# One-hot rows made behind the activations, list matmuls behind the down product, in a one-core MoE layer kernel

## Chip, cores and metric

One core of one Trainium2 chip runs the whole layer as one program. The metric is the time of one execution on the device in microseconds (us): median of three runs, with the lowest and highest. Engines: TensorE (PE for its matmuls, PEld for its weight loads), VectorE (DVE), ScalarE (ACT), GpSimd (POOL) and SyncE (SP, which issues the weight transfers).

## What is computed

A layer over 1024 tokens of width 1024: a gated mixer (recurrence and spatial gating), then a mixture of 32 experts, of which each token takes 4. The change lies in the expert part, which the reference computes over sorted rows:

```python
gu = xb @ w_gu[e] + b_gu[e]                 # 1024 -> 2048
g, lin = jnp.split(gu, 2, axis=-1)
g = jnp.minimum(g, SWIGLU_LIMIT)
lin = jnp.clip(lin, -SWIGLU_LIMIT, SWIGLU_LIMIT)
act = g * jax.nn.sigmoid(SWIGLU_ALPHA * g) * (lin + 1.0)
return act @ w_down[e] + b_down[e]          # 1024 -> 1024
...
out = zeros.at[row_tok].add(ys * row_gate)  # back to the tokens
```

## The kernel before

The dense part fills the first 440 us or so. Then the work of the experts is cut into **units** of 32 rows and **items** of 1 to 4 units of one expert; an expert with more than 128 rows has several items. There are 47 items with 143 units in this run. All five engines run the same loop over items `g`, each with its own instruction stream and tied to the others by semaphores only.

**TensorE**, per item. `gate_and_linear` multiplies 32 rows with the gate and linear weights: contraction tiles k = 0 to 3 of all units first (half 0), then k = 4 to 7 of all units (half 1). `units_down` goes through the units from the highest to unit 0. After it, `down_of(g)` multiplies the activations with the down weights, unit by unit in the same order. The PSUM banks of `down` are two, 4 + u % 2, so a `down` waits for VectorE to have drained the one before the last: `dn_drained` is the semaphore, and its count starts two ahead (`SPARE`). It is thus the third `down` of an item that waits for the result of the item's first.

Two small groups of matmuls prepare later items. `make_list(n)` (L1171, 8 matmuls of 6 columns) multiplies a one-hot matrix with the token table `cur6` into bank 6 and gives the tokens of an item; `repeat_rows(n)` (L1183, 4 matmuls) spreads the copied list over the partitions into bank 7. Before the change `make_list(g + 5)` stands between gate/linear and down, and `repeat_rows(g + 5)` behind down. `signal` is one tiny matmul (L1269) that only increments a semaphore.

Weights come in 12 chunks of 1 MB for each expert: 0 to 7 gate and linear, 8 to 11 down. Each chunk has one place in SBUF only. SyncE waits on `freed[q]` until the last item of the expert has used chunk q, and then issues the load of the next expert's chunk q, in the order of q (after chunk 3 it issues eight small transfers of biases). `freed[0]` to `freed[5]` are incremented by the matmuls of unit 0, which is the last in order; `freed[6]`, `freed[7]` by the first two matmuls of `make_list`, `freed[8]` to `freed[10]` by `down` of unit 0 and `freed[11]` by the first matmul of `repeat_rows`.

**VectorE**, per item: three values of the item's table are read into registers; `block_rows(g + 1)` transposes the gathered rows of the next item (L1802); `make_onehot(g + 3)` reads two more values, copies `cur6` (L1784) and compares slots with ranks (L1794); `rows_here(g + 4)` copies the repeated rows out of PSUM (L1670); `make_idx(g + 2)` (L1675 to L1679) and `make_gates(g + 2)` (L1685, L1686) make gather indices and gates. Then for each unit `activate` (L1849 to L1864), whose last instruction is a transpose that lets TensorE's `down` of that unit start. Then `read_list(g + 5)` (L1665), a copy of the gates `gate_cur` (L1881), and for each unit `result` (L1871, L1874), whose first instruction drains the down bank. VectorE takes its instructions in the order written.

**GpSimd**: when `make_idx(g + 2)` is done it gathers the rows of item g + 2 with four indirect transfers (L682); then it scatters the results of item g, one indirect transfer that adds for each unit (L693). **ScalarE** scales the transposed rows of the next item (L879, half 0 after `freed[3]`, half 1 after `freed[7]`) and makes the sigmoids (L889).

Of the kernel before, what the change touches and what calls it, by code (L numbers as in the profile page):

```python
# [23 lines left out]
KT = D // P  # L24
# [133 lines left out]
def build(nc, ins, out):  # L158
# [9 lines left out]
    with ExitStack() as ctx:  # L168
# [3 lines left out]
        def sem(name):  # L172
            return ctx.enter_context(nc.semaphore(name))
# [195 lines left out]
        freed = [sem(f"freed{q}") for q in range(CHUNKS)]  # L369
# [557 lines left out]
        def _(pe):  # L927
# [276 lines left out]
            def gate_and_linear(u, half, first=False, between=None):  # L1204

                for k in range(4 * half, 4 * half + 4):
                    pe.wait_ge(w_arrived[k], SEMW if first else arrived)
                    rhs = gu_slab(k).rearrange("p (a n) -> p a n", a=2)
                    for j in range(4):
                        last = pe.matmul(psum[32 * j:32 * j + 32, u, :].rearrange("p (a n) -> p a n", a=2),  # L1210
                                         izT[:, k, u * UNIT:(u + 1) * UNIT], rhs[:, :, 256 * j:256 * j + 256],
                                         start=(k == 0), stop=(k == KT - 1), skip_group_check=True)
                    if u == 0 and k < KT - 2 and not first:
                        last.then_inc(freed[k], 1)
                    if between is not None:
                        between(k % 4)
                if half == 1 and not first:
                    last.then_inc(gu_made, 1)
# [48 lines left out]
            def signal(sem_):  # L1267

                pe.matmul(psum[0:1, 5, 0:8], ident_b[:, 0:1], ident_b[:, 0:8], start=True, stop=True,  # L1269
                          skip_group_check=True).then_inc(sem_, 1)  # L1270
# [32 lines left out]
            by_units(pe, units, 2, first_2b)  # L1303
            repeat_rows(4)
            by_units(pe, units, 1, first_1b)
            signal(freed[4])
            signal(freed[5])
            signal(gu_made)
            last_item = pe.snap(total - 1)

            def gate_and_linear_of(g):

                pe.wait_ge(z_made[0], g + 1)
                units_down(pe, units, lambda u: gate_and_linear(u, 0))
                pe.wait_ge(z_made[1], g + 1)
                units_down(pe, units, lambda u: gate_and_linear(
                    u, 1, between=lambda k: load_word(g + 1, k) if k < 2 and u == 0 else None))

            def down_of(g):

                make_list(g + 5, release=(freed[6], freed[7]))
                units_down(pe, units, down)
                repeat_rows(g + 5, release=(freed[11],))

            with pe.Fori(0, last_item) as g:
                down_of(g)
# [6 lines left out]
        def _(dve):  # L1333
# [328 lines left out]
            def read_list(n):  # L1662

                dve.wait_ge(list_made, n)
                dve.tensor_copy(lst_b, psum[:, 6, 0:6]).then_inc(list_read, 1)  # L1665
# [159 lines left out]
            with dve.Fori(0, total) as g:  # L1825
                count_ = [0]

                def step(ins_):

                    count_[0] += 1  # L1830
                    ins_.then_inc(dve_chain, 1)
                    dve.wait_ge(dve_chain, g * STEPS + (base + count_[0]))

                units = dve.to_reg(item_value(dve, IT_UNITS, g, 1, UMAX))
                prior = item_value(dve, IT_BEFORE, g, 0, MAX_UNITS)
                place = item_value(dve, IT_PLACE, g, 0, NE - 1)
                bias_at = dve.snap((place % 2) * BIAS)
                block_rows(g + 1)
                make_onehot(g + 3)
                rows_here(g + 4, step)  # L1840
                make_idx(g + 2, step)
                make_gates(g + 2, step)

                def activate(u):

                    dve.reg_add(made, made, 1)
                    gate_u, lin_u = gate_sb[:, u % 2, :], lin_sb[:, u % 2, :]
                    dve.wait_ge(gu_made, made)
                    dve.tensor_tensor(gate_u, psum[:, u, 0:256], bias_rows[:, bass.ds(bias_at, 256)], ALU.add  # L1849
                                      ).then_inc(gate_biased, 1)  # L1850
                    dve.scalar_tensor_tensor(out=lin_u, in0=psum[:, u, 256:512], scalar=1.0,
                                             in1=bias_rows[:, bass.ds(bias_at + 256, 256)], op0=ALU.add, op1=ALU.add
                                             ).then_inc(lin_biased, 1)
                    dve.wait_ge(gate_biased, made)
                    dve.tensor_scalar(gate_u, gate_u, LIMIT, None, ALU.min).then_inc(gate_made, 1)  # L1855
                    dve.wait_ge(lin_biased, made)
                    dve.tensor_scalar(lin_u, lin_u, LIMIT + 1.0, 1.0 - LIMIT, ALU.min, ALU.max).then_inc(lin_made, 1)
                    dve.wait_ge(lin_made, made)
                    dve.wait_ge(sig_made, made)
                    dve.tensor_tensor(gsig_sb[:, u % 2, :], gate_u, sig_sb[:, u % 2, :], ALU.mult).then_inc(gsig_made, 1)  # L1860
                    dve.wait_ge(gsig_made, made)
                    dve.tensor_tensor(act_sb[:, u % 2, :], lin_u, gsig_sb[:, u % 2, :], ALU.mult).then_inc(act_made, 1)  # L1862
                    dve.wait_ge(act_made, made)
                    dve.transpose(actT[:, u, :, :], act_sb[:, u % 2, :].rearrange("p (n k) -> p k n", k=KT)).then_inc(at_made, 1)  # L1864

                def result(u):

                    dve.reg_add(results, results, 1)
                    dve.reg_add(drained, drained, 1)
                    dve.wait_ge(dn_made, results)  # L1870
                    dve.tensor_tensor(y_sb[:, u, :], psum[:, 4 + u % 2, 0:256],  # L1871
                                      bias_rows[:, bass.ds(bias_at + 512, 256)], ALU.add).then_inc(dn_drained, 1)
                    dve.wait_ge(dn_drained, drained)
                    dve.scalar_tensor_tensor(out=y_sb[:, u, :], in0=y_sb[:, u, :], scalar=gate_cur[:, u:u + 1],  # L1874
                                             in1=g2_rows[:, :], op0=ALU.mult, op1=ALU.mult).then_inc(y_made, 1)

                dve.wait_ge(bias_in, place * (8 * SEMW) + 8 * SEMW)
                dve.sem_inc(may_start, 1)
                units_down(dve, units, activate)
                read_list(g + 5)  # L1880
                step(dve.tensor_copy(gate_cur, gate_of[:, bass.ds(g * UMAX, UMAX)]))  # L1881
                dve.wait_ge(acc_out, prior * SEMW + SEMW * TT)
                dve.sem_inc(may_start, 1)
                units_down(dve, units, result)
                assert count_[0] == STEPS

            dve.wait_ge(fing_in, SEMW)
# [30 lines left out]
```

## Time and profile before

| | us |
|---|---|
| median of 3 runs | 2081.16 (2080.45 to 2083.56) |
| the profiled execution, its own time | 2070.52 |
| its span, first to last instruction | 2068.8 |
| TensorE matmuls busy | 1935.1 (94% of the span) |
| VectorE busy | 996.9 (48%) |
| GpSimd busy | 504.3 (24%) |
| ScalarE busy | 352.7 (17%) |
| mean granted TensorE clock | 0.979 of full speed |

The span begins with the first instruction and ends with the last; the execution's own time is 1.7 us longer. The profiled execution was 10.6 us shorter than the median of the three timed runs. A row of the trace gives the start in us from the span's start, the length in us, engine, line, operation, and in brackets how long the engine sat idle before it and what ended that. Lines are those of the kernel before.

### The profile page before, as it was taken

The numbers are of one execution on the slowest core, as the hardware profiler recorded it, in microseconds if no ns is written. First come the engines' busy times: TensorE is split into PE (matmuls) and PEld (weight loads), VectorE is DVE, ScalarE is ACT, GpSimd is POOL, SyncE is SP. The second block draws the span as 40 slices with busy tenths as digits, with TensorE's granted clock in tenths as the row PEclk, the third lists the DMA queues.
The fourth block names the chain that finished last, engine by engine and source line by source line (L and its number), as shares of the span: only waits on it lengthen the run. The fifth ranks groups of instructions, "written<-read, shape, count | busy, mean of one in ns | idle before, by whom it ended". The sixth has DMA issues, their size and how long they took to land.

```text
span 2068.8 us, 53221 instructions
## 1 busy us (share of the span) xinstructions
PE 1935.1 (94%) x20256; PEld 804.0 (39%) x20257; DVE 996.9 (48%) x2268; ACT 352.7 (17%) x727; POOL 504.3 (24%) x536
## 2 busy tenths in 40 slices
PE   3999989978999999999999999999999999999994
PEld 3444444533333333334343343334333343344332
DVE  7656636354444435344444344444444454444434
ACT  3243221321110101111111111111111111110012
POOL 1100022132222222323232322333323233222221
PEclk9999999989999999999999999999999999999997
DMA  9233306332771864949596979889798797999975
GB/s 371 82 142 122 122 0 208 138 138 88 264 291 27 323 230 124 394 158 363 188 351 210 394 254 353 323 283 385 288 379 307 279 387 280 395 388 350 343 286 183
DMA packets 128956, 527.19 MB, mean 255 GB/s; under 512 B 17184, under 2 KB 47920, under 8 KB 79760
## 3 DMA queue, kind: packets, MB, share of 16 engines
q1 hardware_dynamic: 95152, 470.33, 58.7%
q0 software_dynamic: 33568, 56.29, 11.8%
q8 instruction: 19, 0.31, 0.1%
q14 instruction: 25, 0.20, 0.0%
q10 hardware_dynamic: 192, 0.06, 0.0%
HBM read 494.22 MB, written 32.38 MB: 255 GB/s over the span
## 4 chain that ended last, share of the span: by engine, by line
PE 80%; DMA 13%; DVE 3%; SPq 1%; issue 1%; ACT 1%; POOL 1%; DVEq 0%; ACTq 0%; POOLq 0%
PE psum L1210 40%; PE psum L1230 21%; DMA big<-in_exp_w_gu_dram 10%; PE psum L968 8%; PE psum L1127 5%; PE psum L1064 2%; DMA big<-in_exp_w_down_dram 2%; DVE gacc L1368 1%; PE psum L996 1%; PE psum L1171 1%; DVE r L1892 0%; SPq L491 0%; PE psum L985 0%; SPq L501 0%; DMA big<-in_w_out_dram 0%
## 5 line engine op out<-in xcount | busy, mean ns | idle before, releaser
L1210 PE MATMUL psum<-big,r 128*32 128x512 f32 x9152 | 1007.0, 598 | 34.0 <-DMA big<-in_exp_w_gu_dram 26.6
L1210 PEld LDWEIGHTS psum<-big,r 128*32 128x32 f32 x9152 | 290.9, 111 | 703.3 <-issue 648.7
L1230 PE MATMUL psum<-big,r 128*32 128x256 f32 x9152 | 512.0, 384 | 15.3 <-DVE r L1864 14.2
L693 POOL DMA_INDIRECT acc_rows<-r,scatter_idx x143 | 227.0, 1587 | 824.7 <-DVE r L1874 792.7
L1230 PEld LDWEIGHTS psum<-big,r 128*32 128x32 f32 x9152 | 295.3, 111 | 210.5 <-DVE r L1864 14.5
L879 ACT ACTIVATE r<-r,shift 128x128 f32<-128x128 f32 x376 | 154.2, 481 | 906.7 <-PE psum L1210 851.7
L1849 DVE TENSOR_TENSOR r<-psum,r 128x256 f32<-128x256 f32 x143 | 60.6, 424 | 362.3 <-PE psum L1210 359.6
L682 POOL DMA_INDIRECT r<-hs_rows,gather_idx x192 | 190.8, 994 | 86.4 <-issue 45.1
L1871 DVE TENSOR_TENSOR r<-psum,r 128x256 f32<-128x256 f32 x143 | 60.7, 425 | 279.8 <-PE psum L1230 279.8
L968 PE MATMUL psum<-r,big 128*128 128x512 f32 x384 | 166.3, 593 | 1.1 <-DVE r L1397 1.1
L1802 DVE STREAM_TRANSPOSE r<-r 128x1024 f32<-128x1024 f32 x47 | 97.8, 2082 | 108.8 <-issue 108.8
L889 ACT ACTIVATE r<-r 128x256 f32<-128x256 f32 x143 | 59.5, 416 | 440.6 <-DVE r L1855 440.6
L1127 PE MATMUL psum<-big,r 128*128 128x512 f32 x256 | 112.2, 594 | 1.1 <-DMA big<-in_w_out_dram 0.9
L968 PEld LDWEIGHTS psum<-r,big 128*128 128x128 f32 x384 | 72.6, 190 | 91.2 <-issue 91.2
L1864 DVE STREAM_TRANSPOSE r<-r 128x256 f32<-128x256 f32 x143 | 93.7, 655 | 4.9
L1860 DVE TENSOR_TENSOR r<-r 128x256 f32<-128x256 f32 x143 | 61.0, 426 | 50.1 <-ACT r L889 50.1
L1874 DVE SCALAR_TENSOR_TENSOR r<-r,g1row,g_rows 128x256 f32<-128x256 f32 x143 | 69.3, 485 | 5.1
L1127 PEld LDWEIGHTS psum<-big,r 128*128 128x128 f32 x256 | 47.8, 190 | 59.5 <-issue 57.8
L679 POOL COPY gather_idx<-r 128x4 int32 (+1 forms) x48 | 8.9, 186 | 233.1 <-DVE r L1679 233.1
L1368 DVE SCALAR_TENSOR_TENSOR gacc<-big,cact,gacc 128x512 f32<-128x512 f32 x84 | 63.1, 752 | 3.0
L1862 DVE TENSOR_TENSOR r<-r 128x256 f32<-128x256 f32 x143 | 60.8, 425 | 4.9
L1794 DVE TENSOR_TENSOR r<-r 128x1024 bf16 x50 | 61.0, 1220 | 0.3
(278 smaller groups left out, 916.4 us busy)
## 6 DMA issues: line engine op xcount, KB each, us to landing
big<-in_exp_w_gu_dram SPq DMA_DIRECT2D x256, 1024.0 KB, 14.5
big<-in_exp_w_down_dram SPq DMA_DIRECT2D x128, 1024.0 KB, 20.5
big<-in_ada_w_dram SPq DMA_DIRECT2D x12, 2048.0 KB, 13.0
r<-in_x_dram SPq DMA_DIRECT2D x16, 512.0 KB, 12.8
big<-in_w_in_dram SPq DMA_DIRECT2D x4, 2048.0 KB, 19.7
r<-in_exp_b_gu_dram SPq DMA_DIRECT2D x128, 64.0 KB
big<-in_w_out_dram SPq DMA_DIRECT2D x2, 2048.0 KB, 13.6
hs_rows<-r POOLq DMA_DIRECT2D x8, 512.0 KB, 2.9
```

What stands on the lines that cost most here:

```text
L682: pool.indirect_dma_start(z_quarters[:, u, :], None, hs_quarters, bass.IndirectOffsetOnAxis(ap=gather_idx[:, u:u + 1], axis=0)).then_inc(r ...
L693: pool.indirect_dma_start(acc_quarters, bass.IndirectOffsetOnAxis(ap=scatter_idx[:, u:u + 1], axis=0), y_sb[:, u, :], None, bounds_check=4 ...
L879: ins_ = act.activation(izT[:, k, :].rearrange("p (u n) -> p u n", u=UMAX), z_blocks[:, :, k, :], ACT.Identity, bias=shift2[:, 1, k:k + 1] ...
L968: last = pe.matmul(b, w[:, k, m * P:(m + 1) * P], zT[:, k, th * 512:(th + 1) * 512], start=(k == 0), stop=(k == KT - 1))
L1127: last = pe.matmul(b, src[:, ct % CT, t * P:(t + 1) * P], ring(("wout", dh))[:, ct, :], start=(ct == 0), stop=(ct == 2 * CT - 1))
L1210: last = pe.matmul(psum[32 * j:32 * j + 32, u, :].rearrange("p (a n) -> p a n", a=2), izT[:, k, u * UNIT:(u + 1) * UNIT], rhs[:, :, 256 * ...
L1230: ins_ = pe.matmul(psum[32 * i:32 * i + 32, 4 + u % 2, 0:256], actT[:, u, f, :], down_slab(f)[:, 256 * i:256 * i + 256], start=(f == 0), s ...
L1368: ins_ = dve.scalar_tensor_tensor(out=a, in0=w[:, k, :], scalar=cact[:, k:k + 1], in1=a, op0=ALU.mult, op1=ALU.add)
L1794: dve.tensor_tensor(onehot, slots.unsqueeze(1).broadcast_to([P, TT, SLOTS]), ranks.unsqueeze(2).broadcast_to([P, TT, SLOTS]), ALU.is_equal ...
L1802: dve.transpose(z_blocks, z_quarters.rearrange("p u (n k) -> p u k n", k=KT)).then_inc(z_blocked, 1)
L1864: dve.transpose(actT[:, u, :, :], act_sb[:, u % 2, :].rearrange("p (n k) -> p k n", k=KT)).then_inc(at_made, 1)
L1874: dve.scalar_tensor_tensor(out=y_sb[:, u, :], in0=y_sb[:, u, :], scalar=gate_cur[:, u:u + 1], in1=g2_rows[:, :], op0=ALU.mult, op1=ALU.mul ...
```

## The change

VectorE's `make_onehot(g + 3)` moves from behind `block_rows` to behind the activations, ahead of `gate_cur` and the results; `read_list(g + 5)` moves from behind the activations to behind the results. TensorE's `make_list(g + 5)` moves from ahead of the down product to behind it, and its first matmul releases `freed[11]`. `repeat_rows` moves from behind the down product of item g to the middle of the gate/linear product of item g + 1 (the same rows are made, `g + 4` in the new numbering inside the function, where g is the item that is computed). Chunk 6 is released by gate/linear's own matmul, chunk 7 by a new `signal` matmul.

```diff
-                    if u == 0 and k < KT - 2 and not first:
+                    if u == 0 and k < KT - 1 and not first:
                         last.then_inc(freed[k], 1)
...
-            signal(freed[4])
-            signal(freed[5])
+            for k in range(4, 7):
+                signal(freed[k])
             signal(gu_made)
...
                 units_down(pe, units, lambda u: gate_and_linear(u, 0))
+                repeat_rows(g + 4)
                 pe.wait_ge(z_made[1], g + 1)
...
             def down_of(g):
 
-                make_list(g + 5, release=(freed[6], freed[7]))
+                signal(freed[7])
                 units_down(pe, units, down)
-                repeat_rows(g + 5, release=(freed[11],))
+                make_list(g + 5, release=(freed[11],))
...
                 block_rows(g + 1)
-                make_onehot(g + 3)
                 rows_here(g + 4, step)
...
                 units_down(dve, units, activate)
-                read_list(g + 5)
+                make_onehot(g + 3)
                 step(dve.tensor_copy(gate_cur, gate_of[:, bass.ds(g * UMAX, UMAX)]))
                 dve.wait_ge(acc_out, prior * SEMW + SEMW * TT)
                 dve.sem_inc(may_start, 1)
                 units_down(dve, units, result)
+                read_list(g + 5)
```

## Rows read from the trace of the kernel before

**Rows 1.** The page: busy time, share of the span and instructions of each engine.

```profile
PE 1935.1 (94%) x20256; PEld 804.0 (39%) x20257; DVE 996.9 (48%) x2268; ACT 352.7 (17%) x727; POOL 504.3 (24%) x536
```

**Rows 2.** The page, costliest groups: xcount | busy us, mean ns | idle before, releaser.

```profile
L1210 PE MATMUL psum<-big,r 128*32 128x512 f32 x9152 | 1007.0, 598 | 34.0 <-DMA big<-in_exp_w_gu_dram 26.6
...
L1230 PE MATMUL psum<-big,r 128*32 128x256 f32 x9152 | 512.0, 384 | 15.3 <-DVE r L1864 14.2
```

**Rows 3.** The timeline of an item of four units, PE and DVE.

```profile
1037.45 0.35 PE L1171 MATMUL psum<-g1row,r 128*128 128x6 bf16 x8
1037.74 14.02 PE L1230 MATMUL psum<-big,r 128*32 128x256 f32 x256
...
1040.19 0.67 DVE L1864 STREAM_TRANSPOSE r<-r 128x256 f32<-128x256 f32 x1
...
1040.81 0.17 DVE L1881 COPY g1row<-r 128x4 f32 x1
1042.01 0.42 DVE L1871 TENSOR_TENSOR r<-psum,r 128x256 f32<-128x256 f32 x1 [1.03 <-PE psum L1230]
...
1051.69 0.25 PE L1183 MATMUL psum<-g1row,r 128*128 128x6 bf16 x4
1051.87 13.94 PE L1210 MATMUL psum<-big,r 128*32 128x512 f32 x128
```

**Rows 4.** The timeline of an item of three units, gate copy and first result.

```profile
1290.27 0.15 DVE L1881 COPY g1row<-r 128x4 f32 x1
1291.56 0.42 DVE L1871 TENSOR_TENSOR r<-psum,r 128x256 f32<-128x256 f32 x1 [1.14 <-PE psum L1230]
```

**Rows 5.** The timeline of DVE ahead of the loop: a one-hot matrix behind a short copy.

```profile
476.11 0.16 DVE L1665 CAST g1row<-psum 128x6 bf16<-128x6 f32 x1 [5.92 <-PE psum L1171]
477.51 0.18 DVE L1784 COPY g1row<-r 128x48 bf16 x1 [1.24 <-issue]
477.77 1.23 DVE L1794 TENSOR_TENSOR r<-r 128x1024 bf16 x1
```

**Rows 6.** DVE's sequencer by line: count, ns min/median/max, first to last start.

```profile
L397 DVEq FUSED_REGOPS  x1: 57/57/57, 563.5 to 563.5; - x1
...
L397 DVEq SEQ_ASSERT  x1: 23/23/23, 564.9 to 564.9; - x1
...
L1881 DVEq FUSED_REGOPS  x1: 76/76/76, 1040.3 to 1040.3; - x1
```

**Rows 7.** The timeline of the first item (four units), DVE and PE.

```profile
508.54 0.67 DVE L1864 STREAM_TRANSPOSE r<-r 128x256 f32<-128x256 f32 x1
...
510.38 0.42 DVE L1871 TENSOR_TENSOR r<-psum,r 128x256 f32<-128x256 f32 x1 [1.05 <-PE psum L1230]
...
510.91 7.11 PE L1230 MATMUL psum<-big,r 128*32 128x256 f32 x128 [0.87 <-issue]
```

**Rows 8.** The timeline of an item of one unit and the item behind it.

```profile
572.10 6.20 PE L1230 MATMUL psum<-big,r 128*32 128x256 f32 x64 [4.57 <-DVE r L1864]
...
583.38 25.10 PE L1210 MATMUL psum<-big,r 128*32 128x512 f32 x232 [1.92 <-DMA big<-in_exp_w_gu_dram]
```

**Rows 9.** Busy us by engine in stretches; then PEclk, DMA share, GB/s.

```profile
572.10:578.20 6.10, 6.10 (x64) 2.76 (x64) 0.06 (x1) 0.00 (x0) 1.74 (x3) 0.58 1.02 414
...
1187.90:1196.00 8.10, 8.10 (x80) 2.48 (x80) 5.32 (x14) 0.83 (x2) 0.00 (x0) 1.00 1.01 421
1196.00:1206.00 10.00, 10.00 (x191) 6.03 (x192) 4.61 (x13) 1.96 (x5) 2.45 (x2) 1.00 0.14 22
```

**Rows 10.** TensorE's timeline: a wait for gate/linear chunk 7 (one of seven).

```profile
1365.83 7.93 PE L1210 MATMUL psum<-big,r 128*32 128x512 f32 x72 [1.77 <-DMA big<-in_exp_w_gu_dram]
```

**Rows 11.** The page, DMA queues: packets, MB, share of 16 engines.

```profile
q1 hardware_dynamic: 95152, 470.33, 58.7%
q0 software_dynamic: 33568, 56.29, 11.8%
```

**Rows 12.** TensorE's timeline: three signal matmuls ahead of the loop.

```profile
494.80 0.22 PE L1269 MATMUL psum<-ident_b 128*1 128x8 bf16 x3
```

## Prediction

> **What bounds the kernel now.** I read the page first: TensorE is busy 94% of the span [rows 1]. Its two large groups take 1519 of its 1935 us and sat idle only 34.0 and 15.3 us in all: 26.6 us for gate/linear weights, 14.2 us for VectorE's activation transposes [rows 2]. So no more than some 40 us can be won by better order in the expert loop, while anything put on TensorE's path is paid at once. Then I went through the timeline of whole items, because a share cannot say which wait ends last. The typical item runs without a gap: list matmuls at 1037.45, down from 1037.74, row repeat at 1051.69, next gate/linear at 1051.87 [rows 3]. The list costs 0.29 us there, the repeat 0.18 us, and a `down` of one unit (1051.69 - 1037.74) / 4 = 3.49 us. VectorE looks idle half of the time, but at one place its order has little slack, and the change puts work exactly there.
>
> **VectorE behind the last activation.** The third `down` of an item waits until the first result has been drained. Before, in the frame of the first list matmul (that is, the end of gate/linear): third down at 0.29 + 2 x 3.49 = 7.26 us. VectorE starts the last activation transpose at 2.74 us, the gate copy at 3.36, the first result at 4.56, drained at 4.98 [rows 3]: 2.3 us of slack. The bracket names TensorE as releaser of that result, but the first item shows that this time is VectorE's own: there TensorE had been done and idle for 0.87 us, the result still came 1.05 us behind the gate copy, and TensorE started 510.91 - 510.80 = 0.11 us after the drain [rows 7].
>
> After, `make_onehot` lies between. Step by step from the start of the last transpose: (1) two register reads ahead of L1784. In the prologue L1784 started 1.40 us after the start of the instruction ahead of it [rows 5]; in the loop each read has one more address operation of 0.06 us, so 1.55; the sequencer's reads ran from 563.5 to 564.9 there, which agrees [rows 6]. (2) L1784 to L1794, 0.26 us [rows 5]. (3) L1794, 1.23 us, less the 0.05 us by which consecutive rows overlap (1040.19 + 0.67 against 1040.81): 1.17 [rows 3, 5]. (4) gate copy to result 1.20, (5) result 0.42, (6) to TensorE 0.11 [rows 3, 7]. Sum 4.71 us. The third down can start at 2.74 + 4.71 = 7.45 us. Without a wait TensorE would be there at 0.07 + 6.98 = 7.05 us, with the signal at 0.22 / 3 = 0.07 [rows 12]. So a new wait of 0.40 us. In items of three units gate copy to result is 1.29 us [rows 4], and the wait 0.49 us.
>
> An item of four units then costs 0.07 (signal) + 0.40 more: 0.47 us; of three units 0.56 us. The list and the repeat cost the same wherever they stand, since before they were in no gap either. Items of one or two units have no third down. From TensorE's timeline I counted 17 items of four units (the first included), 17 of three, 11 of two, 2 of one.
>
> **What is hidden in a DMA wait.** Seven items wait for chunk 7 in half 1, for 1.3 to 2.4 us [rows 10]. Up to that point the transfer engines have been saturated since the last item but one (DMA share 1.01 up to 1196, then 0.14) [rows 9], so the time of arrival is set by transfers, and a delay of TensorE in the down stage of the three-unit item that precedes in that stretch is given back. I find 8 of the 17 three-unit items inside such a stretch. Four-unit items are not. Sum: 16 x 0.47 + 9 x 0.56 = 7.5 + 5.0 us. Signals of two-unit items outside a stretch: 0.3 us.
>
> **The first item** is special: its activations run back to back on VectorE, so they set the time. They start 1.2 us earlier without the one-hot work, last transpose at 507.3 instead of 508.54; plus 4.71 the third down at 512.05 instead of 510.91 [rows 7]: 1.1 us later, 0.1 us for the list behind it. TensorE would then be idle 3.2 us ahead of it, where it was 0.87. After the 4.57 us of idle in a one-unit item the granted clock was 0.58 and one down took 6.20 us instead of 3.49 [rows 8, 9], 2.7 us lost; for 3.2 us of idle I take 2.0, between 0 and that 2.7. First item: 3.2 us.
>
> **One-unit items.** Here TensorE waits for VectorE, 4.57 us ahead of down [rows 8], and the one-hot work at VectorE's front is part of that wait. Without it the activation starts up to the 1.23 us of L1794 earlier [rows 5]; twice 1.15 is 2.3 us. But both are followed by weight waits (1.92 us and more) [rows 8], in a stretch whose transfers began earlier; I take 0, bound -2.3.
>
> **What is won on the DMA side.** `repeat_rows` now comes after half 0, so `make_idx` and the gather of an item of three units come some 4 us later than before: half 0 of three units takes 3 x 13.94 / 4 = 10.4 us [rows 3], and `rows_here` used to follow the one-hot work, by my reading of the timeline some 6.5 us into such an item. In the seven items with a chunk-7 wait about 60% of the gather then falls behind the arrival. A gather is 0.5 MB; by queue 1 a MB costs 0.587 x 2068.8 / 470.33 = 2.6 us of all engines, by queue 0 it costs 0.118 x 2068.8 / 56.29 = 4.3 us [rows 11], so a gather is 1.3 to 2.2 us and 60% of it 0.8 to 1.3. I take 0.8, as large rows of a gather are nearer to plain transfers: 7 x 0.8 = -5.6 us (bounds 0 and -9). The earlier release of chunk 6 (by 0.9 us) I cost at nothing: where TensorE waits for weights the engines are saturated, and elsewhere it does not wait; bound: within the same -9. Chunk 7 and chunk 11 are released at nearly the same point. The move of `read_list` behind the results delays VectorE's next item by 0.15 us, covered by TensorE's half 0; if that were gone it would be 47 x 0.15 = 7 us.
>
> **Sum.** 7.5 + 5.0 + 0.3 + 3.2 - 5.6 = +10.4 us. On the profiled execution 2070.52 gives 2080.9; the median of the runs lies 10.6 above it, so I carry the difference over: 2081.16 + 10.4 = 2091.5 us.
>
> **Rivals.**
> A, the register reads are hidden. If VectorE's sequencer reads ahead while the transpose waits for its operand, (1) shrinks by up to 0.45 us (the transpose's predecessor starts that much earlier), and the third down waits no more. Cost: 0.07 x 25 = 1.8, first item 2.5, gather -5.6: -1.3 us, 2080. Against it: the gate copy's register operation is at 1040.3, behind the transpose's start at 1040.19 [rows 3, 6], and in the prologue 1.24 us of issue stood between the copy and L1784, unhidden [rows 5]. Chance 0.18.
> The Trainium skill (Perfetto Trace Analysis, DVE / Act Engine Instruction) describes VectorE's sequencer as ready to fetch the next instruction once one has been pushed into the wait queue, before its semaphores are met; by that rule the time would be A's, and the 1.24 us of issue do not look like it.
> B, nothing is given back: the DMA stretch follows TensorE after all, and the gather does not matter. 7.5 + 17 x 0.56 + 0.8 + 3.2 = +21 us, 2102. For it: the releases of chunks 8 to 11 sit behind the new wait; against it the saturated share in rows 9. Chance 0.17.
> C, faster. The moved gather and the early chunk 6 empty the weight waits, of which there are 26.6 us [rows 2]. It decides once they give back over 20.2 us (16.0 of cost and 4.2 to leave the noise); all 26.6 give 2081.2 + 16.0 - 26.6 = 2070.6. For it: the engines are saturated, so each byte moved out of the stretch counts; against it: only seven items have their gather moved past a wait, and chunk-3 waits come before any moved gather. Chance 0.08.
> My forecast (the new wait of 0.3 to 0.5 us in 25 items, partly paid back): 0.57, own range 2085 to 2098.
>
> **Numbers.** Differences under 0.2% (4.2 us) are what a measurement of this kernel can hardly tell from none. Range 2078 to 2103: from A with some relief to B. Slower: 0.53 of my 0.57 and all of B, 0.70. Within 0.2%: most of A and a little of mine, 0.19. Faster: C and the lower end of A, 0.11.
>
> **What would show it.** In the timeline after: in items of three and four units the down group splits after two units, third down with 0.3 to 0.5 us idle, and starts about 0.11 us behind L1871's end; L1784 about 1.5 us behind the last transpose's start; one-hot L1794 ends before L1881. In the first item the third down near 512 at a lower clock. Chunk-7 waits shorter by some 0.8 us in seven items; one-unit items with idle under 4 us ahead of down. Wrong if the third down starts without idle (then A), if the items behind two-unit items get longer by the full wait (then B), or if the clock falls elsewhere through the new short waits.

## The result, and the profile after

The changed kernel takes 2109.23 us, median of four runs (2107.03 to 2110.45), beside 2080.8 us of the kernel before on the same chip (four runs, 2076.44 to 2083.56). The ratio is 1.0128, 95% interval 1.0114 to 1.0141: slower by 28 us between the medians, 27 us by the ratio. The forecast of 2091.5 had the sign and fell short by 18 us; its range ended at 2103.

The page of the changed kernel, first the busy row, then the two groups of rows 2 (count | busy us, mean ns | idle before, releaser):

```profile
PE 1954.0 (93%) x20300; PEld 847.8 (40%) x20301; DVE 1007.3 (48%) x2268; ACT 352.7 (17%) x727; POOL 504.8 (24%) x536
...
L1210 PE MATMUL psum<-big,r 128*32 128x512 f32 x9152 | 1015.1, 597 | 19.1 <-DMA big<-in_exp_w_gu_dram 11.9
L1230 PE MATMUL psum<-big,r 128*32 128x256 f32 x9152 | 527.9, 383 | 51.4 <-issue 32.0
```

Against [rows 1, 2], idle time ahead of the down product rose from 15.3 to 51.4 us, most of it under "issue", which is how a wait for VectorE's drain shows; idle time ahead of gate/linear fell from 34.0 to 19.1. So both things of the forecast are there, the new wait and the relief on the DMA side, and both are larger than I had them. (The kernel before profiled a second time, below, has 21.8 and 30.3 us in these two places.)

The timeline of a four-unit item after the change, the place of [rows 3]; VectorE's activations (L1849 first, L1864 last of each), GpSimd's fetches (L682) and TensorE:

```profile
935.14 1.03 POOL L682 DMA_INDIRECT r<-hs_rows,gather_idx  x1 [0.84 <-POOL gather_idx L679]
...
936.57 0.42 DVE L1849 TENSOR_TENSOR r<-psum,r 128x256 f32<-128x256 f32 x1 [2.40 <-PE psum L1210]
...
939.04 0.96 POOL L682 DMA_INDIRECT r<-hs_rows,gather_idx  x1 [0.30 <-issue]
...
941.11 0.42 DVE L1849 TENSOR_TENSOR r<-psum,r 128x256 f32<-128x256 f32 x1 [1.41 <-PE psum L1210]
...
944.12 0.38 DVE L1849 TENSOR_TENSOR r<-psum,r 128x256 f32<-128x256 f32 x1
...
946.32 7.09 PE L1230 MATMUL psum<-big,r 128*32 128x256 f32 x128
...
949.46 0.66 DVE L1864 STREAM_TRANSPOSE r<-r 128x256 f32<-128x256 f32 x1
951.06 0.18 DVE L1785 COPY g1row<-r 128x48 bf16 x1 [0.94 <-issue]
951.32 1.23 DVE L1795 TENSOR_TENSOR r<-r 128x1024 bf16 x1
952.46 0.17 DVE L1881 COPY g1row<-r 128x4 f32 x1
953.67 0.42 DVE L1871 TENSOR_TENSOR r<-psum,r 128x256 f32<-128x256 f32 x1 [1.04 <-PE psum L1230]
...
954.19 7.11 PE L1230 MATMUL psum<-big,r 128*32 128x256 f32 x128 [0.78 <-issue]
```

Two readings. From the last transpose to the third down product it is 954.19 - 949.46 = 4.73 us; the forecast's chain was 4.71. But the last transpose starts 949.46 - 946.31 = 3.15 us behind the end of gate/linear and not 2.74, and the reason stands three rows higher: the second activation starts 4.54 us behind the first, where TensorE finishes a unit every 3.44, and the third and fourth then run back to back to catch up. The second one's idle time is put down to TensorE although TensorE had finished that unit: its matmul ends at 939.63, the increment of `gu_made` that it carries arrives at 940.91 in the record of semaphore events. That is 1.28 us behind the end; the usual distance is 0.04.

In three-unit items the catch-up has one activation less to work with, and the wait is longer: most wait 1.3 to 1.5 us where no down weight is late. In one- and two-unit items and the first item (rows 8, 7):

```profile
516.13 8.62 PE L1230 MATMUL psum<-big,r 128*32 128x256 f32 x128 [2.96 <-issue]
...
579.09 3.86 PE L1230 MATMUL psum<-big,r 128*32 128x256 f32 x64 [3.62 <-DVE r L1864]
...
980.58 3.66 PE L1230 MATMUL psum<-big,r 128*32 128x256 f32 x64 [0.29 <-DVE r L1864]
...
1402.91 3.66 PE L1230 MATMUL psum<-big,r 128*32 128x256 f32 x64 [1.37 <-issue]
```

516.13 is the third down product of the first item: idle 2.96 us ahead of it instead of 0.87 [rows 7], and 8.62 instead of 7.11 us long. 579.09 is the one-unit item: 3.62 us of idle, formerly 4.57, and a down product of 3.86 instead of 6.20 [rows 8]. 980.58 is the second down product of a two-unit item, which waits for an activation; I had no cost there. 1402.91 is a three-unit item.

The clock in those places (the columns are those of rows 9: stretch, busy us by engine, granted clock, DMA share, GB/s):

```profile
516.10:524.70 8.60, 8.56 (x129) 4.89 (x129) 2.18 (x5) 0.00 (x0) 4.62 (x3) 0.82 0.27 32
579.10:583.00 3.90, 3.90 (x69) 2.52 (x70) 1.57 (x3) 0.00 (x0) 2.10 (x3) 1.00 1.01 417
730.10:735.40 5.30, 5.26 (x64) 2.68 (x64) 1.50 (x3) 0.00 (x0) 2.16 (x3) 0.68 1.01 416
```

After 2.96 us of idle the granted clock was 0.82 over the first item's second half of down (0.54 in its first 3.4 us, 1.00 in the rest); after 3.62 us in the one-unit item it was 1.00, where 4.57 us had cost it [rows 9]. The second one-unit item (730.10) did pay, with 3.38 us of idle ahead: 0.68, and 5.35 us for its product. The length of the idle time alone does not tell which.

### The profile page after: what moved, and what is told of

Same layout as the page of the kernel before. It is cut to its first block, busy times and chain, and to the rows that moved or that the text cites. A ratio compares the mean times of both kernels' runs of the same rounds, so it can differ in the third digit from the quotient of the medians.

```text
span 2108.4 us, 53354 instructions
## 1 busy us (share of the span) xinstructions
PE 1954.0 (93%) x20300; PEld 847.8 (40%) x20301; DVE 1007.3 (48%) x2268; ACT 352.7 (17%) x727; POOL 504.8 (24%) x536
## 4 chain that ended last, share of the span: by engine, by line
PE 83%; DMA 9%; DVE 4%; issue 2%; ACT 1%; POOL 1%; DVEq 0%; ACTq 0%; SPq 0%; POOLq 0%
PE psum L1210 43%; PE psum L1230 21%; PE psum L968 8%; DMA big<-in_exp_w_down_dram 6%; PE psum L1127 5%; PE psum L1064 2%; DMA big<-in_exp_w_gu_dram 2%; DVE gacc L1369 1%; PE psum L1171 1%; PE psum L996 1%; DVE r L1893 0%; PE psum L985 0%; PE psum L1183 0%; DVE r L1864 0%; DMA big<-in_w_out_dram 0%
## 5 line engine op out<-in xcount | busy, mean ns | idle before, releaser
L1210 PE MATMUL psum<-big,r 128*32 128x512 f32 x9152 | 1015.1, 597 | 19.1 <-DMA big<-in_exp_w_gu_dram 11.9
L1230 PE MATMUL psum<-big,r 128*32 128x256 f32 x9152 | 527.9, 383 | 51.4 <-issue 32.0
L1210 PEld LDWEIGHTS psum<-big,r 128*32 128x32 f32 x9152 | 290.3, 110 | 655.9 <-issue 626.9
L1230 PEld LDWEIGHTS psum<-big,r 128*32 128x32 f32 x9152 | 335.8, 111 | 240.7 <-issue 69.5
L682 POOL DMA_INDIRECT r<-hs_rows,gather_idx x192 | 189.3, 986 | 85.0 <-issue 44.4
L1849 DVE TENSOR_TENSOR r<-psum,r 128x256 f32<-128x256 f32 x143 | 58.6, 410 | 171.6 <-PE psum L1210 158.6
L1671 DVE COPY g1row<-psum 128x24 f32<-128x24 f32 x50 | 9.0, 181 | 260.9 <-PE psum L1183 260.7
L1864 DVE STREAM_TRANSPOSE r<-r 128x256 f32<-128x256 f32 x143 | 93.4, 653 | 4.9
L1860 DVE TENSOR_TENSOR r<-r 128x256 f32<-128x256 f32 x143 | 60.9, 426 | 50.5 <-ACT r L889 48.3
```

The costliest lines, as they stand in the source:

```text
L682: pool.indirect_dma_start(z_quarters[:, u, :], None, hs_quarters, bass.IndirectOffsetOnAxis(ap=gather_idx[:, u:u + 1], axis=0)).then_inc(r ...
L1230: ins_ = pe.matmul(psum[32 * i:32 * i + 32, 4 + u % 2, 0:256], actT[:, u, f, :], down_slab(f)[:, 256 * i:256 * i + 256], start=(f == 0), s ...
```

## Experiments

The first four split the change. All ratios are to the kernel before, run beside.

### The repeat alone

```diff
+                repeat_rows(g + 4)          # between the halves of gate/linear
                 pe.wait_ge(z_made[1], g + 1)
...
-                repeat_rows(g + 5, release=(freed[11],))
+                signal(freed[11], 7)        # a signal matmul, into bank 7
```

> The kernel before with one part of the change alone: the repeat of the rows stands in the middle of gate/linear; one-hot matrix and list stay where they were. Theory A (the whole loss is the new wait of the third down product for the one-hot matrix): the time is that of before, 2081 +/- 3 us, and the second activation of an item starts when it did. Theory B (part of the loss is that TensorE's signals of finished gate/linear products reach VectorE 1.2 to 1.4 us late once GpSimd's gather lies under the activations): the gather starts behind the repeat here too, so the second activation starts some 1.3 us late as in the changed kernel; only two-unit items pay for it (about 0.3 us at the second down product), so 2081 to 2086 us.

Measured: 2079.12 us, ratio 0.9993 (0.9984 to 1.0003). Free: inside theory A's range and 2 us under theory B's. The profile has the late second activations in all lengths of item, so theory B's fact is there without the one-hot move, and costs nothing in the sum: the idle time ahead of gate/linear is 25.6 us instead of the 34.0 and 30.3 of the two profiles of the kernel before.

### The one-hot matrix put back to the front

```diff
                 block_rows(g + 1)
+                make_onehot(g + 3)
                 rows_here(g + 4, step)
...
                 units_down(dve, units, activate)
-                make_onehot(g + 3)
```

> The changed kernel with the one-hot matrix alone put back to the front of VectorE's item, ahead of the copy of the repeated rows. Theory A: the third down product no longer waits (7.05 us of down for the last two units, no gap), and nearly all of the loss of 28 us is gone: 2078 to 2086 us. Theory B: the same wait goes, but the signals stay late, since the gather lies where it lay: second activation 1.3 us late, 0.3 us in each two-unit item, 2084 to 2092 us.

Measured: 2080.44 us, ratio 0.9986 (0.9973 to 0.9999): theory A's range holds it, theory B's begins at 2084. List, repeat and the earlier release of chunk 6 together change nothing beyond the noise; all of the 28 us come with the one place of `make_onehot`.

### The one-hot matrix ahead of the last result

```diff
                 def result(u):
 
+                    if u == 0:
+                        make_onehot(g + 3)
...
-                make_onehot(g + 3)
```

> The changed kernel with the one-hot matrix made between the result of the second unit and that of the first, that is under the last down product and still ahead of the list. Both theories: the third down product does not wait for the one-hot matrix in items of 2 to 4 units; only the four one-unit items keep it. Theory A: 2078 to 2088 us. Theory B: late signals remain in the profile, 2084 to 2094 us.

Measured: 2121.35 us, ratio 1.0188 (1.0171 to 1.0205): slower than the change. The third down product waits no more, but now the list does. From the groups of this kernel:

```profile
L1171 PE MATMUL psum<-g1row,r 128*128 128x6 bf16 x400 | 17.6, 167 | 28.0 <-DVE r L1795 27.6 <-issue 0.4
```

I had overlooked what stands ahead of the matrix on VectorE: the result of the second unit, which waits for the second to last down product. From there the matrix has 3.5 us, the length of one down product, and it needs the result, the two reads and itself, some 4. Both theories missed this one. Gate/linear shows another 25.2 us of idle time under issue in this kernel; what makes it is open.

### The gather behind the activations

```diff
                 pool.wait_ge(idx_made, turn + 1)
+                if not isinstance(turn, int):
+                    pool.wait_ge(hot_made, turn + 3)
```

> The changed kernel in which GpSimd's gather waits for the item's one-hot matrix too, so that it lies behind all the activations instead of under them. Theory A (the one-hot matrix alone): the third down product waits as long as before (0.8 us in four-unit, 1.4 us in three-unit items), 2107 to 2112 us, or more if the gather is now late for the next item. Theory B: no late signals are left, second activations start as in the kernel before, the wait shrinks to some 0.4 us in four-unit and 0.6 us in three-unit items: 16 x 0.4 + 17 x 0.8 = 20 us less, 2086 to 2094 us.

Measured: 2159.74 us, ratio 1.0372 (1.0355 to 1.0389). As a way to win time it failed, and neither theory had its 50 us over the change: the gather, which precedes the item's scatters on GpSimd, now holds them up behind the activations. How the 50 us divide is open. As a probe it tells: two activations, the fetches behind them, and two pieces of the down product (line numbers are 2 higher here):

```profile
656.63 0.43 DVE L1851 TENSOR_TENSOR r<-psum,r 128x256 f32<-128x256 f32 x1 [2.41 <-PE psum L1212]
...
659.94 0.42 DVE L1851 TENSOR_TENSOR r<-psum,r 128x256 f32<-128x256 f32 x1 [0.22 <-PE psum L1212]
...
673.67 1.02 POOL L684 DMA_INDIRECT r<-hs_rows,gather_idx  x1 [0.84 <-POOL gather_idx L681]
...
673.96 8.68 PE L1232 MATMUL psum<-big,r 128*32 128x256 f32 x128 [0.49 <-issue]
...
677.66 0.95 POOL L684 DMA_INDIRECT r<-hs_rows,gather_idx  x1 [0.30 <-issue]
...
679.70 0.42 DVE L1873 TENSOR_TENSOR r<-psum,r 128x256 f32<-128x256 f32 x1 [4.47 <-PE psum L1232]
```

The second activation is on time again (3.31 us behind the first), and the third down product waits 0.49 us instead of 0.78. The lateness moved with the gather: now it is the signal of a down product that comes late, behind the fetches, so the result at 679.70 starts late and TensorE's last product of the item with it (8.68 us for what takes 7.11).

### The kernel before once more

No diff: it is the kernel before, for a second profile.

> The kernel before once more, unchanged, to have a second profile of it: its first one (2070.52 us) lies under all 19 of its timed runs (2078.3 to 2088.2). Theory B (the late signals come with the place where the repeat and the gather now lie): no late signals here, second activations some 3.4 us after the first. Theory C (late signals while GpSimd issues its gathers belong to most runs of every version, and the first profile was one without them): TensorE's signals that fall under a gather arrive 0.3 to 2.5 us late here too, the second down product shows idle time behind the activations that the first profile did not have, and the profiled time is 2078 us or more.

Measured: 2082.21 us, ratio 0.9995 (0.9983 to 1.0007), span of the profiled execution 2085.3 us. Theory C's signs are there. A two-unit item of it:

```profile
1067.47 1.03 POOL L682 DMA_INDIRECT r<-hs_rows,gather_idx  x1 [0.84 <-POOL gather_idx L679]
...
1069.14 0.42 DVE L1849 TENSOR_TENSOR r<-psum,r 128x256 f32<-128x256 f32 x1 [2.65 <-issue]
...
1071.42 0.95 POOL L682 DMA_INDIRECT r<-hs_rows,gather_idx  x1 [0.30 <-issue]
...
1073.67 0.42 DVE L1849 TENSOR_TENSOR r<-psum,r 128x256 f32<-128x256 f32 x1 [1.46 <-PE psum L1210]
```

and the same kind of item in the profile that the prediction rests on:

```profile
1060.85 1.03 POOL L682 DMA_INDIRECT r<-hs_rows,gather_idx  x1 [0.84 <-POOL gather_idx L679]
...
1062.63 0.42 DVE L1849 TENSOR_TENSOR r<-psum,r 128x256 f32<-128x256 f32 x1 [2.75 <-PE psum L1210]
...
1064.73 1.13 POOL L682 DMA_INDIRECT r<-hs_rows,gather_idx  x1 [0.30 <-issue]
...
1066.06 0.42 DVE L1849 TENSOR_TENSOR r<-psum,r 128x256 f32<-128x256 f32 x1 [0.33 <-PE psum L1210]
```

Same program, same overlap, and 0.33 us of idle ahead of the second activation instead of 1.46. Of TensorE's some 950 increments in the expert loop none of the first profile came more than 0.15 us behind its matmul; in the second some 260 did, and in every other profile of a version that gathers, some 100 to 240 of them. The first profiled execution (2070.52 us) also lies below all timed runs of the kernel before (the lowest of 25 on this chip took 2076.39). It was one without late signals; the runs that make up the median have them, as far as their times can tell.

### The register reads at the front

```diff
+                values = onehot_values(g + 3)     # the two reads
                 block_rows(g + 1)
...
-                make_onehot(g + 3)
+                make_onehot(g + 3, values)
```

> The changed kernel in which VectorE reads the two register values that the one-hot matrix needs at the front of its item; the matrix itself stays behind the activations. If the third down product waits for the chain activations, two register reads, copy, comparison, result, then the chain loses the 1.55 us of the reads: nothing of the wait is left in four-unit items (0.8 us) and 0 to 0.4 us of 1.4 us in three-unit items; 16 x 0.8 + 17 x 1.1 + some 3 us of the rest = 34 us less at most, and no less than 20 us: 2078 to 2090 us. If the wait had another cause (bank or register conflicts of the matrix with the down product), it would fall by less than half: above 2097 us.

Measured: 2084.53 us, ratio 1.0001 (0.9988 to 1.0013). Taking 1.55 us out of a chain of 4.7 gives back all that can be told from noise. In the timeline, waits of the down product under "issue" behind the first item fall from 31 with 29.1 us to 9 with 2.2 us.

### The one-hot matrix behind the first results

```diff
+                def result_1():
+                    by_units(dve, units, 2, result_2)   # results of units 3 and 2
+                    make_onehot(g + 3)
+                    result(1)
```

> The changed kernel with the one-hot matrix made behind the result of the third unit (two-unit items: ahead of the first result; one-unit items as in the change), so that the results that the third and fourth down products wait for come first and the matrix is still ahead of the list. All theories: no wait at the third down product and none of the list for the matrix (which was 27.6 us when it stood one result later); 2076 to 2084 us.

Measured: 2082.0 us, ratio 1.0 (0.9986 to 1.0014). One result earlier than in the third experiment, no loss is left in the time. The profile still has the list wait for the matrix in the 11 two-unit items, 2.5 us in all, and 8.7 us of idle time under issue ahead of gate/linear, where the third experiment had 25.2.

### Plain transfers in place of the gather

```diff
-                    pool.indirect_dma_start(z_quarters[:, u, :], None, hs_quarters,
-                                            bass.IndirectOffsetOnAxis(ap=gather_idx[:, u:u + 1], axis=0)
-                                            ).then_inc(rows_in, SEMW)
+                    pool.dma_start(z_quarters[:, u, :], hs_quarters[u * P:(u + 1) * P, :]).then_inc(rows_in, SEMW)
```

In the changed kernel:

> The changed kernel in which each item's four indirect DMAs of GpSimd that fetch the rows are four plain DMAs of the same size from fixed rows (so the tokens that the experts see are not the chosen ones; the amount of work is the same). Theory C (TensorE's signals are held back while GpSimd issues an indirect DMA, and the change puts that under the activations): no second activation starts late, the third down product waits only 0.4 us in four-unit and 0.5 to 0.6 us in three-unit items, and 16 x 0.4 + 17 x 0.8 + 10 x 0.3 = 23 us of the loss go: 1.003 to 1.006 of the kernel before, and less if the before gains nothing. Theory A (the held signals are a sideshow of the trace; the chain of the one-hot matrix alone costs the 28 us): the ratio stays at 1.012 to 1.014.

In the kernel before:

> The same exchange of the gather in the kernel before, the reference for the run above. Theory C: its held signals lie where little waits for them, so it gains 2 to 10 us (down to the first profile's 2070): ratio 0.995 to 0.999. Theory A: no change, 0.999 to 1.001.

Measured: 2100.26 us, ratio 1.0055 (1.0036 to 1.0073) for the changed kernel, and 2089.48 us, 1.001 (0.999 to 1.003), for the one before. With these transfers the experts see fixed rows, so the result is not the layer's; the amount of work is. The change costs 0.45% of 2088, 9.4 us (the two intervals together leave some 1.5 to 17), where the rows come by plain transfers, and 27 by the same measure where they are gathered. The four-unit item of the first of the two, its transfers, first two activations, first and third down product (2 lines less here):

```profile
997.37 2.28 POOL L682 DMA_DIRECT2D r<-hs_rows  x4 [0.61 <-POOL gather_idx L679]
999.03 0.43 DVE L1847 TENSOR_TENSOR r<-psum,r 128x256 f32<-128x256 f32 x1 [2.40 <-PE psum L1208]
...
1002.33 0.42 DVE L1847 TENSOR_TENSOR r<-psum,r 128x256 f32<-128x256 f32 x1 [0.20 <-PE psum L1208]
...
1008.77 7.09 PE L1228 MATMUL psum<-big,r 128*32 128x256 f32 x128
...
1016.34 7.11 PE L1228 MATMUL psum<-big,r 128*32 128x256 f32 x128 [0.47 <-issue]
```

No late activation in this item; the wait is 0.47 to 0.50 us in every four-unit item behind the first (which waits 4.39 us) and 0.56 or 0.57 in those three-unit items that do not wait for a down weight first. The expectation for the second kernel was wrong, it gained nothing. By the sums over the stages of its profile (as in the table below) its two-unit items took 9.7 us less than in the kernel before and the gate/linear stages of its longer items 10.9 us more, so the exchange is no clean removal: it changes the waits for weights too.

### Fewer fetches

An item's gather always fetches four quarters; here only as many as the item has units, and a plain DMA of one short row keeps the count.

```diff
+                    with pool.If_lt(units, u + 1):
+                        pool.dma_start(z_quarters[0:1, u, 0:64], hs_quarters[0:1, 0:64]).then_inc(rows_in, SEMW)
+                    with pool.Else():
+                        fetch(u)
```

On the kernel of the second experiment, with the one-hot matrix at the front:

> The kernel with the one-hot matrix at the front (second run of this study), in which GpSimd fetches only the quarters of rows that the item has units for; of the quarters left out a plain DMA of one short row takes the place, to keep the count. 45 of 188 large fetches go, 5.6 MB. Theory C (signals of TensorE are held while GpSimd issues the fetches, and their traffic counts in the stretches bound by transfers): the held windows get 1.3 us shorter per fetch left out, less weight is late: 5 to 15 us under the kernel before, 0.993 to 0.998. If neither matters, or the branches ahead of the fetches on GpSimd eat it: 0.998 to 1.001.

On the kernel before:

> The same exchange alone, in the kernel before. Here the held signals lie under gate/linear of long items, where nothing waits for them, so only the transfers count: 0 to 8 us under the kernel before, 0.996 to 1.000.

On the changed kernel:

> The same exchange in the changed kernel. Theory C: the fetches under the activations are fewer in the 30 items whose next but one has less than four units, so some second activations start earlier and the third down product waits less: 5 to 12 us under the changed kernel, ratio 1.007 to 1.011. If the wait is the chain of the one-hot matrix alone, the ratio stays 1.012 to 1.014, less what the transfers give as in the run above.

Measured: 2072.02 us, ratio 0.9947 (0.9929 to 0.9964); 2073.73 us, 0.995 (0.9933 to 0.9966); 2093.32 us, 1.0047 (1.003 to 1.0063). The first of them has the lowest median of the study, 10 us under the kernel before; its interval overlaps that of the second, so the exchange gives this and not the new order. By the ratios the exchange gives 17 us in the changed kernel, more than either theory had, and 10 in the one before, where I had at most 8. The 7 us between (some 1 to 12 by the intervals) I put down to the fetches left out, which no longer lengthen the wait. The last of the three, the changed kernel with fewer fetches, holds both cases side by side (lines 10 higher). A four-unit item during which two quarters are fetched (for the item after the next) (L683; L692 are the short ones):

```profile
998.29 0.99 POOL L683 DMA_INDIRECT r<-hs_rows,gather_idx  x1 [0.30 <-issue]
...
999.28 1.13 POOL L692 DMA_DIRECT2D r<-hs_rows  x2
...
1001.69 0.42 DVE L1859 TENSOR_TENSOR r<-psum,r 128x256 f32<-128x256 f32 x1 [0.17 <-PE psum L1220]
...
1010.98 0.66 DVE L1874 STREAM_TRANSPOSE r<-r 128x256 f32<-128x256 f32 x1
1015.69 1.67 PE L1240 MATMUL psum<-big,r 128*32 128x256 f32 x25 [0.47 <-issue]
```

and the next item, with four:

```profile
1043.61 0.96 POOL L683 DMA_INDIRECT r<-hs_rows,gather_idx  x1 [0.30 <-issue]
...
1045.85 0.43 DVE L1859 TENSOR_TENSOR r<-psum,r 128x256 f32<-128x256 f32 x1 [1.59 <-PE psum L1220]
...
1054.21 0.67 DVE L1874 STREAM_TRANSPOSE r<-r 128x256 f32<-128x256 f32 x1
...
1058.92 1.29 PE L1240 MATMUL psum<-big,r 128*32 128x256 f32 x20 [0.98 <-issue]
```

1015.69 - 1010.98 and 1058.92 - 1054.21 are both 4.71 us, the forecast's chain to the hundredth. Only the start of the last transpose differs, and the wait is 0.47 in one and 0.98 in the other.

## Why the prediction was wrong

The account first. I take the second profile of the kernel before and that of the changed one, and add up over the items the time from the first to the last down matmul, and from there to the next item's first (gate/linear with its waits), in us:

| items | down, before | down, changed | gate/linear, before | gate/linear, changed |
|---|---|---|---|---|
| 16 of four units | 218.3 | 233.5 | 470.3 | 469.3 |
| 17 of three | 175.7 | 198.1 | 389.6 | 370.2 |
| 11 of two | 76.1 | 86.8 | 169.8 | 165.0 |
| 2 of one | 10.4 | 8.5 | 25.2 | 23.0 |
| the first | 17.3 | 21.1 | | |

Down rises by 50.3 us, gate/linear falls by 27.4; the difference of 22.9 is that of the spans (2108.4 - 2085.3 = 23.1). By items: +14.2 us in those of four units, +3.0 in those of three, +5.9 in those of two, -4.1 in the two of one, +3.8 in the first.

- **The chain behind the last transpose** (4.71 us): right, 4.71 and 4.73.
- **The last transpose at 2.74 us**: this is the step that failed. It was read from the old order, in an execution without late signals. The change moves GpSimd's four fetches under the activations; I costed their 4 us of delay as traffic only, and not what else they touch. Under them TensorE's signals come late, the second activation starts 1.1 us late, and the last transpose starts at 3.15 us in four-unit items and 1398.12 - 1394.44 = 3.68 in three-unit ones. With that the down stage costs 15.2 / 16 = 0.95 us more instead of 0.40, and 22.4 / 17 = 1.32 instead of 0.49 (in three-unit items waits for down weights are in it).
- **The size of the wait itself** was too small as well. Here is the start of the down product in a four-unit item and in the next one, first in the kernel before (its second profile), then in the changed kernel (whose next item starts at 946.32), then in the changed kernel with plain transfers (whose item before starts at 1008.77):

```profile
615.46 14.02 PE L1230 MATMUL psum<-big,r 128*32 128x256 f32 x256
...
657.49 14.02 PE L1230 MATMUL psum<-big,r 128*32 128x256 f32 x256
...
903.29 7.09 PE L1230 MATMUL psum<-big,r 128*32 128x256 f32 x128
911.16 7.11 PE L1230 MATMUL psum<-big,r 128*32 128x256 f32 x128 [0.78 <-issue]
...
1051.49 7.09 PE L1228 MATMUL psum<-big,r 128*32 128x256 f32 x128
```

From item to item that is 42.03, 43.03 and 42.72 us. The forecast had 0.47 us for such an item; 0.69 is there without one late signal, and 1.00 with them, so the late signals are some 0.3 of the 0.5 us missed. The idle time in brackets understates it: it counts from the modelled end of a row. With plain transfers the third product starts 1016.34 - 1008.77 = 7.57 us behind the first, 0.64 later than the 6.93 of the kernel before, beside 0.47 us of idle. Without late signals the last transpose starts some 2.86 us behind the signal matmul (1016.34 - 4.71 - 1008.77), and not 2.74, and TensorE would have been there at 6.93, where I had 7.05.
- **Two-unit items** (0.3 us in all): 5.9 us. They have no third down product, but the second one waits for its activation, which is late by the same cause: with plain transfers, and with the gather behind the activations, their down stage is 6.7 us long, as in the first profile, and 7.9 in the changed kernel. Of the 10.7 us of their down stage 4.8 were there before, ahead of the first down product. The wait is as long with the one-hot matrix at the front (86.8 us of down in the second experiment).
- **What is given back in three-unit items** (4.5 us of the wait and 5.6 of the gather): 19.4 us of gate/linear. With the one-hot matrix at the front it takes 377.7 us, so the new place of the repeat and the gather is worth 389.6 - 377.7 = 11.9 there; but the down stage of these items takes 181.9 us in that kernel, 6.2 more than before, in waits for down weights. What stays is 5.7 us, the size of my term for the gather. The other 377.7 - 370.2 = 7.5 us is what the wait had taken first, where I had 4.5.
- **First item** (3.2 us): 3.8 us; its last two down products took 8.62 - 7.11 = 1.5 us longer, where I had 2.0 for the clock. **One-unit items** (0, bound -2.3): -4.1 us, beyond the bound. In one of the two the granted clock stayed at 1.00; that the shorter idle time did it is not shown, as with plain transfers the same product took 6.58 us after 3.38 us of idle.
- **The sum**: by this account costs of 45.5 us (50.3 less the 4.8 moved) stand against 20.5 forecast, and returns of 22.6 against 10.1; 6.2 us of both is waiting that moved from gate/linear to down. The errors partly cancel and leave 12.5 us; the other 5 are that the medians differ by 28 us and these two spans by 23. Against the second experiment's profile, which differs by the place of the one-hot matrix alone, four-unit items take 17.9 us more and three-unit items 9.2, where I had 7.5 and 5.0.
- **With plain transfers** the 9.4 us measured lie beside the forecast's 10.4, but that is luck and no proof of its terms. By the sums over the stages of those two profiles four-unit items take 8.9 us more (7.5 forecast) and three-unit items 6.5 (-0.6 forecast), the whole expert loop 18 us; the start of its first down product, which the change does not touch, was 4.5 us earlier in the one profile.
- **Rivals.** A falls by the runs and by the trace: 951.06 - 949.46 = 1.60 us from the last transpose to L1785. VectorE's sequencer begins the register operations of L397 at 949.5, with the transpose, and not while the transpose waits; moving the reads by hand took the loss away. The Trainium skill (Perfetto Trace Analysis, DVE / Act Engine Instruction), by which the sequencer goes on once an instruction is in the wait queue, is not borne out for these reads. B's time (2102) came nearest, by the wrong way: much was given back, and the cost was about twice as high. C's relief (26.6 us at most) came in part, 22.6 us by stages and 16.4 without the waits that only moved, behind a cost that it had at 16.
- **The 10.6 us between the profile and the median** I carried over as a plain offset. They were a sign that the profiled execution differed in kind from the timed ones: its two-unit items alone took 74.1 + 161.2 = 235.3 us over both stages, and 245.9 in the second profile.

## What to carry to other kernels

Where one profile lies outside the range of the timed runs, take a second before pricing slack in tenths of a microsecond from it. When a change moves an engine's DMA issue, look at what else runs in the new place, signals of other engines included, and not only at the traffic. On an in-order engine, count the register reads of a moved step with it, and ask of each place both who waits behind it and what it waits for itself: one result earlier or later was worth 39 us here.

## What the hardware showed that I had not expected

While GpSimd issues indirect DMAs, increments by TensorE can arrive late. VectorE's hardly do: in the second profile of the kernel before some 260 of TensorE's some 950 were late, and 14 of VectorE's some 1,760. TensorE itself goes on: its rows are contiguous, 13.94 us for half of gate/linear with and without. The receiver starts 1.1 to 1.3 us behind the end of the last fetch in all four cases shown (941.11 against 940.00, 1073.67 against 1072.37, 1045.85 against 1044.57; in the fourth, fetches end at 678.61 and the result starts at 679.70), whatever TensorE finished in between. With two fetches in place of four, or with plain transfers in the changed kernel, the second activation had 0.17 to 0.20 us of idle. Increments are late under scatters too, more briefly (up to 0.8 us in the record of increments of the changed kernel, up to 0.54 in the kernel before with plain transfers, where none of the late ones falls under anything else). The Trainium skill (Perfetto Trace Analysis, Tensor Engine Instruction) puts a matmul's semaphore update behind PSUM's acknowledgement and calls the profiled end an estimate; that agrees with a trace in which rows look regular while signals are 1.28 us late; whether it is this acknowledgement that comes late no run here shows.

What holds the signals is not settled: that they come late with the fetches, move with them and lessen when fetches are left out is shown, the way by which it happens is not. Nor is it settled why the first profile has none: it is one execution of twelve profiled with the gather, and whether it was the chip or the run was not tried.
